# Rotating the latent keys' rope part on POOL inside the input stage, filling the value tile's ones on POOL, and placing the last gate step two keys later

## What was changed

For S the rotation goes from VectorE (DVE), at the head of the preparation stage, to GpSimd (POOL) within the input stage: tiles 0 to 11 and the context keys after tile 13, tiles 12 to 15 after tile 15. The gain is now multiplied in as an operation of its own, in place of a scaled table. The table's load moves to the head of the input stage. The ones of `V` are written by POOL, for both groups. For P `krb` is computed ahead of the squares. The last gate step moves from key 9 to key 11 (S) and from key 6 to key 7 (P).

```diff
--- before.py
+++ after.py
@@ -249,6 +249,7 @@
         J.gbias = N("gbias", [128, 16], F32)
         if isS:
             J.ctxb = N("ctxb", [128, 2, 256], BF16)
+        input_end = B.at
         J.wi = N("wi", [128, 8, 2736], BF16, True)
         assert B.at <= B.end - 8 * 2736 * 2
         if isS:
@@ -306,11 +307,13 @@
         J.wq = N("wq", [128, 3, 768], BF16)
         J.wkv = N("wkv", [128, 2, 1024], BF16)
         J.sqq = N("sqq", [128, 8, 96], F32)
+        assert not isS or input_end <= qt_at
         B.at = qt_at
         J.cs = N("cs", [128, 16, 64], F32)
         J.krb = N("krb", [128, J.NK, 32], BF16)
         J.kr0 = N("kr0", [128, J.NK, 32], F32)
         J.kr1 = N("kr1", [128, J.NK, 32], F32)
+        assert not isS or B.at <= B.end - 8 * 2736 * 2
 
 
         B.at = base
@@ -517,7 +520,7 @@
 
         feature = [(p, b) for b in range(len(key_blocks(J))) for p in range(4)]
         every, lag = (2, 3) if J.isS else (1, 2)
-        rows = {0: 0, 3: 1, 6: 2, 9: 3} if J.isS else {0: 0, 2: 1, 4: 2, 6: 3}
+        rows = {0: 0, 3: 1, 6: 2, 11: 3} if J.isS else {0: 0, 2: 1, 4: 2, 7: 3}
         n = 0
         while n < max(len(feature), J.NK, 7 * every + lag + 1):
             if n < J.NK:
@@ -795,6 +798,7 @@
     def tensor_attend(q, J):
         pe, j = nc.tensor, J.s
         big, trs, sml = (Ring(t, where) for t in ps_p)
+        q.wait_ge(*at_pool.of(j, "krb"))
         q.wait_ge(*at_dve.of(j, "krb"))
         for i, (t0, t1) in enumerate(kr_blocks(J)):
             pt, freed = trs.take((j, "krT", i), at_act, j, "krT", i)
@@ -1194,7 +1198,9 @@
             elif what == "qT":
                 q.wait_ge(*at_pe.of(j, "qT", i))
                 if i == 0:
-                    q.wait_ge(*at_dve.of(j, "krb"))
+                    q.wait_ge(*at_dve.of(j, "Tq"))
+                    q.wait_ge(*at_dve.of(j, "skr"))
+                    q.wait_ge(*at_pe.of(j, "krT", len(kr_blocks(J)) - 1))
                 q.wait_ge(*at_act.of(j, "qT", i - 1))
                 act.copy(out=J.QT[0:96, :, i * 128:(i + 1) * 128], in_=where[(j, "qT", i)][0:96, :].rearrange("p (h t) -> p h t", h=8)).then_inc(*at_act(j, "qT", i))
         q.wait_ge(*at_dve.of(j, "ss"))
@@ -1476,24 +1482,14 @@
         dve.memset(J.onesr[:], 1.0).then_inc(*ml_dve(j, "onesr"))
         if not J.isS:
             dve.memset(J.mb[:], 0.0).then_inc(*ml_dve(j, "mb"))
-        dve.memset(J.V[:, :, :, 64:128], 1.0).then_inc(*at_dve(j, "one"))
+        if not J.isS:
+            dve.tensor_tensor(out=J.krb[:], in0=J.kr[:], in1=gk.to_broadcast([128, 8, 32]), op=ALU.mult).then_inc(*at_dve(j, "krb"))
         dve.tensor_tensor(out=J.kr0[:], in0=J.kr[:], in1=J.kr[:], op=ALU.mult).then_inc(*at_dve(j, "kr2"))
-        q.wait_ge(*at_dve.of(j, "kr2"))
-        dve.tensor_reduce(out=J.skr[:], in_=J.kr0[:], axis=AX.X, op=ALU.add).then_inc(*at_dve(j, "skr"))
         if J.isS:
             q.wait_ge(*l_cs.of(j))
             dve.tensor_tensor(out=J.Tq[:], in0=J.cs[:, 0:8, :], in1=ghr[:, 64:128].unsqueeze(1).to_broadcast([128, 8, 64]), op=ALU.mult).then_inc(*at_dve(j, "Tq"))
-            q.wait_ge(*at_dve.of(j, "Tq"))
-            dve.tensor_tensor(out=J.cs[:], in0=J.cs[:], in1=ghr[:, 0:64].unsqueeze(1).to_broadcast([128, 16, 64]), op=ALU.mult).then_inc(*at_dve(j, "Tk"))
-            q.wait_ge(*at_dve.of(j, "Tk"))
-            q.wait_ge(*at_dve.of(j, "skr"))
-            dve.tensor_tensor(out=J.kr0[:, 0:16, :], in0=J.kr[:, 0:16, :], in1=J.cs[:, :, 0:32], op=ALU.mult).then_inc(*at_dve(j, "k0"))
-            dve.tensor_tensor(out=split(J.kr1[:, 0:16, :]), in0=swapped(J.kr[:, 0:16, :]), in1=split(J.cs[:, :, 32:64]), op=ALU.mult).then_inc(*at_dve(j, "k1"))
-            dve.tensor_tensor(out=J.krb[:, 16:18, :], in0=J.kr[:, 16:18, :], in1=gk.to_broadcast([128, 2, 32]), op=ALU.mult).then_inc(*at_dve(j, "kc"))
-            q.wait_ge(*at_dve.of(j, "k1"))
-            dve.tensor_tensor(out=J.krb[:, 0:16, :], in0=J.kr0[:, 0:16, :], in1=J.kr1[:, 0:16, :], op=ALU.add).then_inc(*at_dve(j, "krb"))
-        else:
-            dve.tensor_tensor(out=J.krb[:], in0=J.kr[:], in1=gk.to_broadcast([128, 8, 32]), op=ALU.mult).then_inc(*at_dve(j, "krb"))
+        q.wait_ge(*at_dve.of(j, "kr2"))
+        dve.tensor_reduce(out=J.skr[:], in_=J.kr0[:], axis=AX.X, op=ALU.add).then_inc(*at_dve(j, "skr"))
         for what, i in prep_order(J):
             if what == "rows":
                 gate_rows(i)
@@ -1742,6 +1738,25 @@
             q.wait_ge(*in_pe.of(j, "ckv", ti - 2))
             pool.tensor_copy(out=J.ckvb[k2][:], in_=J.ckvf[k2][:]).then_inc(*in_pool(j, "ckvb", ti))
             pool.tensor_copy(out=J.kr[:, ti, :], in_=J.latf[k2][:, 640:672]).then_inc(*in_pool(j, "kr", ti))
+            if J.isS and ti == 13:
+                rope_keys(0, 12)
+                q.wait_ge(*l_const.of(9))
+                pool.tensor_tensor(out=J.krb[:, 16:18, :], in0=J.kr[:, 16:18, :], in1=ghr[:, 0:32].unsqueeze(1).to_broadcast([128, 2, 32]), op=ALU.mult).then_inc(*at_pool(j, "kc"))
+            elif J.isS and ti == 15:
+                rope_keys(12, 16)
+
+        def rope_keys(t0, t1):
+            t, n = slice(t0, t1), t1 - t0
+            q.wait_ge(*l_cs.of(j))
+            q.wait_ge(*in_pool.of(j, "kr", t1 - 1))
+            pool.tensor_tensor(out=J.kr0[:, t, :], in0=J.kr[:, t, :], in1=ghr[:, 0:32].unsqueeze(1).to_broadcast([128, n, 32]), op=ALU.mult).then_inc(*at_pool(j, "k0", t0))
+            pool.tensor_tensor(out=split(J.kr1[:, t, :]), in0=swapped(J.kr[:, t, :]), in1=split(ghr[:, 32:64].unsqueeze(1).to_broadcast([128, n, 32])), op=ALU.mult).then_inc(*at_pool(j, "k1", t0))
+            q.wait_ge(*at_pool.of(j, "k0", t0))
+            pool.tensor_tensor(out=J.kr0[:, t, :], in0=J.kr0[:, t, :], in1=J.cs[:, t, 0:32], op=ALU.mult).then_inc(*at_pool(j, "c0", t0))
+            q.wait_ge(*at_pool.of(j, "k1", t0))
+            pool.tensor_tensor(out=J.kr1[:, t, :], in0=J.kr1[:, t, :], in1=J.cs[:, t, 32:64], op=ALU.mult).then_inc(*at_pool(j, "c1", t0))
+            q.wait_ge(*at_pool.of(j, "c1", t0))
+            pool.tensor_tensor(out=J.krb[:, t, :], in0=J.kr0[:, t, :], in1=J.kr1[:, t, :], op=ALU.add).then_inc(*at_pool(j, "krb"))
 
         def gate(ti):
             q.wait_ge(*in_act.of(j, "sig", ti))
@@ -1775,7 +1790,8 @@
         if J.isS:
             load(0)
             load(1)
-        else:
+        pool.memset(J.V[:, :, :, 64:128], 1.0).then_inc(*at_pool(j, "one"))
+        if not J.isS:
             pool.dma_start(out=J.wo[:], in_=w_out.rearrange("(c p) n -> p c n", p=128)).then_inc(*l_wo(j))
         for what, i in prep_order(J):
             if what == "q":
@@ -1906,6 +1922,8 @@
             sp.dma_start(out=J.gqbc[:], in_=g_q.partition_broadcast(128)).then_inc(*l_gain(j, 1))
             sp.dma_start(out=J.gkvbc[:], in_=g_kv.partition_broadcast(128)).then_inc(*l_gain(j, 2))
             sp.dma_start(out=J.gmnbc[:], in_=g_mn.partition_broadcast(128)).then_inc(*l_gain(j, 3))
+            if J.isS:
+                sp.dma_start(out=J.cs[:], in_=rope_v).then_inc(*l_cs(j))
 
         def proj(ti):
             k2 = ti % 2
@@ -1927,7 +1945,6 @@
     def sync_attend(q, J):
         sp, j = nc.sync, J.s
         if J.isS:
-            sp.dma_start(out=J.cs[:], in_=rope_v).then_inc(*l_cs(j))
             for ci, (d, m0) in enumerate(((0, 68), (1, 0))):
                 sp.dma_start(out=J.mb[0:1, m0:m0 + 4], in_=st_m[d].unsqueeze(0)).then_inc(*l_st[ci](j, "m"))
                 sp.dma_start(out=J.Cst[ci][:, :, 0:128], in_=st_C[d].rearrange("h k v -> k h v")).then_inc(*l_st[ci](j, "C"))
```

## The computation

```python
h = _rmsnorm(x, norm1_g) * (1 + sc1) + sh1
mq, mk, mv, mo, gates, q_lat, kv_lat, k_rope = _split_cols(h @ w_in, IN_SIZES)
...
kv = (ckv @ w_kv_up).reshape(B, T, A_HEADS, A_NOPE + A_VDIM)
k_nope, v = kv[..., :A_NOPE], kv[..., A_NOPE:]
k = concatenate([k_nope, broadcast_to(k_rope[:, :, None, :], (B, T, A_HEADS, A_ROPE))], axis=-1)
k = _rmsnorm(k, k_head_g)
if rope is not None:                       # latent tokens only
    k = concatenate([k[..., :A_NOPE], _apply_rope(k[..., A_NOPE:], *rope)], axis=-1)
...
# _apply_rope: x1, x2 = split(x, 2); concatenate([x1 * c - x2 * s, x1 * s + x2 * c])
ha = softmax(q @ k.T * scale) @ v          # latent tokens: over all latent and all context keys
x = x + g1 * (concatenate([hm, ha]) @ w_out)
x = x + g2 * (square(relu(norm2(x) @ w_mlp_up)) @ w_mlp_down)
```

## The kernel as it stood

| what | value |
|---|---|
| time, median of 3 runs | 1432.85 us (1432.54 to 1435.54) |
| profiled execution: time / span of its slowest core | 1440.65 us / 1438.8 us |
| spans of the 8 cores | 1422.8 to 1438.8 us |
| busy in the span: PE / DVE / ACT / POOL | 1143.3 / 597.2 / 599.6 / 387.6 us |
| S: input stage ends, preparation stage ends (about) | 235, 335 us |
| P: preparation stage begins (about) | 960 us |
| 0 to 60 us: PE busy, 16 DMA engines' busy share, GB/s | 9.51 us, 1.05, 169 |
| 212 to 235 us: POOL busy; granted PE clock | 2.22 us; 0.76 |
| 235 to 250 us: PE busy; DVE busy; granted PE clock | 3.89 us; 9.18 us; 0.50 |
| 250 to 290 us: PE busy; DVE busy; granted PE clock | 23.39 us; 30.17 us; 0.84 |

### Its profile

The page is one execution under the profiler, slowest core; times in us unless marked ns, Lnnn a source line. Parts: engine busy times, 40 slices in busy tenths (PEclk is TensorE's granted clock), DMA queues, the critical chain, the costliest instruction groups (busy, mean ns, idle before and its releaser), DMA issues.

```text
span 1438.8 us, 19288 instructions; the slowest of 8 cores (1422.8 to 1438.8 us)
## 1 busy us (share of the span) xinstructions
PE 1143.3 (79%) x6185; PEld 550.5 (38%) x6289; DVE 597.2 (42%) x1095; ACT 599.6 (42%) x1232; POOL 387.6 (27%) x326
## 2 busy tenths in 40 slices
PE   0479885568999887899999827865786658999998
PEld 0234442333443333444444313433443324444443
DVE  1112333765554554633333312236476536333332
ACT  2044543657999994311121125446563313112111
POOL 3010100212212434324424401111133233343243
PEclk9978786879999999999999958988686569999999
DMA  9980104770000304966275951030002159562602
GB/s 175 155 150 1 59 30 72 109 113 3 2 1 3 58 1 105 191 86 87 34 114 59 198 152 38 13 63 22 1 1 30 23 110 199 80 95 34 106 22 96
DMA packets 70277, 103.97 MB, mean 72 GB/s; under 512 B 12356, under 2 KB 42852, under 8 KB 70180
## 3 DMA queue, kind: packets, MB, share of 16 engines
q0 software_dynamic: 43776, 64.02, 31.1%
q1 hardware_dynamic: 26404, 38.72, 9.7%
HBM read 153.55 MB, written 11.70 MB: 115 GB/s over the span
## 4 chain that ended last, share of the span: by engine, by line
PE 65%; DVE 11%; DMA 7%; issue 7%; ACT 7%; POOL 2%; another core or an unknown queue 1%; DVEq 1%; POOLq 0%; ACTq 0%; SPq 0%
PE psm_p L1032 15%; PE pbig_p L1043 15%; PE pst_s L901 5%; PE pbig_p L732 5%; PE pbig_p L751 4%; PE ppo_s L909 4%; DMA waba_S<-w_ada 3%; PE psm_p L721 2%; PE pbig_p L1011 2%; PE pbig_p L741 2%; DMA xt_P<-xp 1%; DMA o_n<-Cst_P 1%; PE pbig_p L878 1%; ACT Eb_S L1213 1%; PE ptr_p L710 1%
## 5 line engine op out<-in xcount | busy, mean ns | idle before, releaser
L1213 ACT ACTIVATE Eb_S<-pst_s,ssk_S 128x512 bf16<-128x512 f32 x288 | 172.3, 715 | 12.4 <-PE pst_s L901 12.0
L901 PE MATMUL pst_s<-QT_S,KT_S 96*128 96x512 bf16 x288 | 110.5, 385 | 6.6 <-ACT Eb_S L1213 3.4
L1274 ACT ACTIVATE rl_S<-psm_p 128x512 bf16<-128x512 f32 x64 | 38.2, 597 | 178.6 <-PE psm_p L1032 177.2
L1043 PE MATMUL pbig_p<-wd_S,ub_S 128*128 128x512 bf16 x501 | 111.7, 379 | 0.8 <-DVE ub_S L1689 0.2
L1043 PE MATMUL pbig_p<-wd_P,ub_P 128*128 128x512 bf16 x501 | 111.6, 379 | 0.6
L1032 PE MATMUL psm_p<-h2T_P,wu_P 128*128 128x512 bf16 x502 | 111.3, 379 | 0.5
L1032 PE MATMUL psm_p<-h2T_S,wu_S 128*128 128x512 bf16 x502 | 111.3, 379 | 0.5
L1274 ACT ACTIVATE rl_P<-psm_p 128x512 bf16<-128x512 f32 x64 | 38.2, 597 | 174.5 <-PE psm_p L1032 173.1
L1853 POOL TENSOR_TENSOR xmid_P<-xmid_P,tmp_P 128x1024 f32<-128x1024 f32 x32 | 75.0, 2345 | 131.7 <-DVE tmp_P L1697 131.7
L1853 POOL TENSOR_TENSOR xmid_S<-xmid_S,tmp_S 128x1024 f32<-128x1024 f32 x32 | 75.0, 2344 | 127.6 <-DVE tmp_S L1697 127.6
L909 PE MATMUL ppo_s<-Eb_S,V_S 128*128 128x512 bf16 x266 | 100.9, 381 | 8.4 <-DVE poc_S L1555 8.3
(11 more groups left out here) (422 smaller groups left out, 2011.9 us busy)
## 6 DMA issues: line engine op xcount, KB each, us to landing
xt_S<-xs SPq DMA_DIRECT2D x16, 512.0 KB, 7.2
wabb_S<-w_ada POOLq DMA_DIRECT2D x8, 1024.0 KB, 8.6
wu_S<-w_up POOLq DMA_DIRECT2D x4, 2048.0 KB, 19.8
wd_S<-w_dn POOLq DMA_DIRECT2D x4, 2048.0 KB, 30.0
wu_P<-w_up POOLq DMA_DIRECT2D x4, 2048.0 KB, 19.5
wd_P<-w_dn POOLq DMA_DIRECT2D x4, 2048.0 KB, 29.4
waba_S<-w_ada POOLq DMA_DIRECT2D x4, 1024.0 KB, 35.1
wi_S<-w_in POOLq DMA_DIRECT2D x4, 1024.0 KB, 61.6
```

Of the source, the lines that this page charges most:

```text
L901: mm = pe.matmul(ps[:, col:col + w], lhsT=J.KT[0:96, h, kt * 128:(kt + 1) * 128], rhs=J.QT[0:96, h, q0:q0 + w], start=True, stop=True)
L1043: mm = pe.matmul(pb[:, nb * 512:(nb + 1) * 512], lhsT=ub[:, fb, cols], rhs=wd[:, fb, nb * 512:(nb + 1) * 512], start=fb == 0, stop=fb == 7)
L1213: e = act.activation(out=J.Eb[n % J.NE][:, col:col + w], in_=where[(j, "st", n)][:, col:col + w], func=AF.Exp, scale=J.ssk[:, kt, h:h + 1])
L1274: act.activation(out=J.rl[fb % 2][:], in_=where[(j, "up", qq, g, fb)][:, :], func=AF.Relu).then_inc(*up_act(j, "rl", qq, g, fb))
```

## Forecast, written ahead of the run

It took S's preparation head, where PE waits for `krb`, as pure latency. Terms -9.3 - 2.3 - 2.5 + 3.1 + 2 gave -9.0 us, of which it kept 8: 1425 us, range 1419.5 to 1430.5 us.

## Measured

New time over old: 0.9943, so faster.

The changed kernel took 1429.0 us, the kernel before on the same chips 1435.54 us (medians of 9 runs each); the ratio is 0.9943, with a 95% interval of 0.9918 to 0.9969. That is 8.2 us less, between 4.5 and 11.8 us. Disturbed executions are left out of the ratio.

A forecast was written before the change was run, and what follows sets the result against it.

The forecast's parts named there:

- PE begins near 236 us, a gain of about 9.3 us: Head of S's preparation stage: `krb` finished before the fence, so PE begins near 236 instead of 245.40 us, 9.3 us gained.
- 2.3 us: P's head before PE starts at 963.31 us: 1.76 us of ones and about 0.6 us of squares leave the way.
- 2 us, and 0.5 us in P: Gate step two keys later frees PE of most of its 4.2 us `flr` wait: 2 us gained, 0.5 in P.
- 512 KB ... at 169 GB/s that is 3.1 us: Kernel start: table's load competes with the first weights on saturated DMA engines, costing 3.1 us, all on PE's way.
- 2 us lost: S's first modulation weights need 19.9 us from issue near 235 us; PE reaches them earlier, key copy alongside: 2 us lost.
- The way to a slower kernel: Table's 256-byte packets delay weights 10 us or more, POOL's V fill delays first query's rope 4 us: about 1437 us; slower 0.04.

## Afterwards

### Why the prediction was right in its sum, and where its steps missed

The prediction was 1425 us, 7.9 us (0.55%) under the 1432.85 us it started from. The measured ratio is 0.9943, 8.2 us (0.57%) less. The main cause of the gain is the one it named: in the latent group, TensorE waited for DVE to fill ones and rotate keys at the head of the preparation stage, and this work now lies with POOL, most of it within the input stage. From the last key copy to the first use of the rotated keys it took 12.9 us before and 4.2 us after, 8.7 us less, and it was 4.2 us on every core in all six profiled executions with the rotation on POOL. But part of it is paid for at the start of the kernel, by more than was forecast. That the sum came out within 0.3 us is luck, as the steps show:

- "PE begins near 236 us, a gain of about 9.3 us": measured 8.7 us, with the same 4.2 us head on all 8 cores. POOL's five last operations took 0.45 us each, close to the 0.40 us taken from its copy. What the sum lacked is the end of POOL's queue: the fence opened 1.5 us after POOL's last operation (end at 238.86 us, next instruction on DVE at 240.34 us), because POOL's drain ended 1.3 us behind that operation. In the kernel before the same drain also took until 1.3 us behind POOL's last operation, but was over before ScalarE's, and the fence opened 0.2 us after ScalarE's last operation.
- "2.3 us" for the context group's head: 3.0 us (from the first operation behind the fence to the first turn of the keys 3.7 us before, 0.7 us after), of which the ones are 2.1 us, by the run that moved them alone.
- "2 us, and 0.5 us in P" (the context group) for the later gate step, because TensorE would be spared most of a 4.2 us wait for `flr`, a tile of the gates that ScalarE writes: this step failed. The wait stayed, at 5.1 us, because ScalarE reaches `flr` later as well, 59.8 us behind the first turn of the keys in place of 52.0. With the steps put back the latent preparation took 0.7 us more, which is within the spread of the cores, and the context one 2.0 us more. And the context gain was given back: with the rope table's load behind x tile 10, the kernel with the late step ran the first 32 us of the following mixed stage at a granted clock of 0.50 in place of 0.77 and took 126.8 instead of 121.9 us for it on the median core. In the changed kernel as timed, that stage took 124.9 us against 122.0 us before. The kernel with this one step put back ran at 0.9909 of the kernel before, that with it late at 0.9917; the intervals overlap, so no loss in time is shown, but neither is the gain. The step makes the slow stretch likelier and does not decide it alone: 22 of 32 cores had one with the step late, 3 of 32 with it early.
- "512 KB ... at 169 GB/s that is 3.1 us", all of it on TensorE's way: the mechanism was right, the term was mis-sized. The first projection matmul started 8.5 us later, right behind the landing of its weights, and 6.9 us of it were left at the end of the input stage. With the load issued behind x tile 3 (the fourth 128 tokens of the input), still in the saturated stretch, it was 7.0 us at the first matmul and 4.3 us at the end of the stage, though x tiles 2 and 3 were on time. So the x tiles that stood behind the table in its queue, which the prediction did not mention, came 20 us late but were not what the first matmul waited for. With the load moved behind x tile 10, where the DMA engines' busy share is 0.3 to 0.4, the kernel ran at 0.9917 (0.9898 to 0.9935): 11.9 us under the kernel before instead of 8.2. The intervals of these two ratios overlap, so the time does not show the cost; that the cost is real rests on the stages: the first projection matmul started at 58.3 to 62.1 us on the eight cores, and at 64.0 to 75.4 us with the load at the start.
- What made the traffic dear is known in part. The Trainium skill's page "DMA: Bandwidth & Descriptors" (Specifications) gives 512 bytes as the smallest transfer that reaches line rate. The trace agrees in that the table's packets of 256 bytes took 30 ns each, 8.5 GB/s per engine, and the x tiles' packets of 4 KB 194 ns, 21 GB/s. But the weights' own packets of 1 KB were no faster, 127 ns or 8.1 GB/s, and all packets of the table together took 3.9 us of the 16 engines, not far from the 3.1 us forecast. The rest of the delay is another thing: when the first part of the projection weights had landed, the engines had moved 9.9 MB before and 11.0 MB after, 0.5 MB of it the table and about 0.6 MB more of weights, of parts issued behind the first. Why those got ahead is not shown.
- "2 us lost" to modulation weights that TensorE would reach too early: this did not show. The first of them landed 10.8 to 17.2 us behind the first turn of the keys, and TensorE took it up 20.1 to 20.7 us behind it (20.5 to 20.9 us before). On the slowest core of either kernel its waits at these matmuls were 3.5 us for ScalarE and 2.2 us for DVE, none for a DMA. The 19.9 us that the prediction used is the median of two loads; the first of the two took 15.3 us in the kernel before. From the first turn of the keys to the first scores the latent group took 87.8 us before and 87.6 us after.
- The way to a slower kernel, weights held up by 10 us or more and a fill of the ones that delays the first query by 4 us, came true in part: the first matmul was 8.5 us late. By the prediction's own terms that way adds up to about 1435 us, not 1437. The fill took 3.98 us on POOL, as much as the 3.90 us on DVE, and no delay shows in the preparation stage.

So the sum by stages is: +6.9 us at the start, -8.7 us at the latent head, -3.0 us at the context head, -1.8 us in the context preparation, +2.9 us back in its mixed stage, together -3.7 us, where the prediction added up to -9.0. The median core's span fell by 5.8 us; the rest, 1.4 us between the latent scores and the latent MLP and 1.7 us from there through the context input stage, less 0.9 us lost ahead of the context MLP, was not traced to a cause. The 8.2 us of the timed runs have an interval of 4.5 to 11.8 us, so they do not tell these sums apart. Neither was it tried whether another trigger than the late gate step could lower the clock in the mixed stage.

### To carry to other kernels

Taking work out of the head of a stage, where one engine waits and all others are idle, pays nearly its full length; but look for what the removed work was covering, since filling the ones elsewhere without loading the table earlier gave 1.7 of 3.9 us. A load that must come earlier belongs in a stretch in which the DMA engines have room, not at the start: here it landed in 5.7 us behind x tile 10 and in 38 us beside the weights, and moving it cost and gave back 7 us of the input stage. The bytes of a load among saturated queues do not give its cost: here it was 3.1 us by bytes, 3.9 us by the packets' own time, and 7.0 to 8.5 us at the first matmul. And of several waits look at the one that ends last: on the slowest core TensorE waited 23 us for DVE at the start, but its weights landed later still.

### What had not been expected of the hardware

Moving one small step by one key tile changed how often TensorE was granted half its clock in the stage after it. In the two kernels, both with the table behind x tile 10, that differ in this alone, it was 0.50 for 32 us in which TensorE was busy for 31.49 us with the step late, on all 8 cores alike, against 0.77 with the step one tile earlier; 2.0 us gained before the stage came with 4.9 us lost in it. Elsewhere the same slow stretch also came with the early step, on a core of the kernel before (busy 31.48 us, clock 0.50). So a busy TensorE can sit at 1.2 GHz for tens of microseconds. Which activity decides it, these runs don't tell. POOL's drain ended 1.3 us behind its last operation in every kernel here, and a fence that waited for it opened 1.5 us behind that operation; one that waited for ScalarE opened 0.2 us behind ScalarE's.
